# The ring of weight slabs of a two-layer hybrid decoder step has four places in place of five

**Profile.** One profiled execution on the slowest core, in us unless ns is written; L12 is line 12 of the kernel. 1 busy time (PEld: TensorE's weight loads), 2 busy tenths in 40 slices (PEclk: granted clock), 3 DMA queues, 4 the chain that ended last, 5 costly groups with the idle time before them and its releaser, 6 DMA issues. The chain is left out here.

```text
span 2739.0 us, 38182 instructions
## 1 busy us (share of the span) xinstructions
PE 2291.6 (84%) x15208; PEld 1916.8 (70%) x15208; DVE 1477.4 (54%) x1960; ACT 816.2 (30%) x1067; POOL 242.0 (9%) x414
## 2 busy tenths in 40 slices
PE   5998979759569598899889988897594895988997
PEld 5998962414258498899879988523142794988997
DVE  4554552893553655555555545438827526555555
ACT  3333430201121234333443334312001212433334
POOL 1000004243100000000010000133340000000000
PEclk9999985888688599999989999768786976999999
DMA  5443423355200044344444544234460000444443
GB/s 202 173 169 139 163 99 86 121 166 155 62 1 17 18 170 160 133 169 170 171 145 173 179 139 154 88 100 135 126 198 19 1 17 33 185 154 139 164 175 125
DMA packets 119538, 341.85 MB, mean 125 GB/s; under 512 B 18145, under 2 KB 75618, under 8 KB 88002
## 3 DMA queue, kind: packets, MB, share of 16 engines
q1 hardware_dynamic: 98482, 292.56, 30.9%
q0 software_dynamic: 17312, 41.78, 5.1%
q10 hardware_dynamic: 3568, 5.07, 0.5%
HBM read 334.28 MB, written 5.07 MB: 124 GB/s over the span
## 5 line engine op out<-in xcount | busy, mean ns | idle before, releaser
L473 PE MATMUL bank<-arena_r 128*128 128x288 f32 x4176 | 1105.1, 297 | 144.3 <-DVE h_r L1450 70.0
L473 PE MATMUL bank<-arena_r,ring_r 128*128 128x288 f32 (+1 forms) x3472 | 1033.0, 298 | 0.0
L473 PEld LDWEIGHTS bank<-arena_r 128*128 128x128 f32 x4176 | 755.7, 191 | 150.7 <-DVE h_r L1450 73.4
L473 PE MATMUL bank<-h_r,arena_r 128*128 128x288 f32 (+1 forms) x2448 | 731.1, 299 | 0.0
L1445 DVE TENSOR_TENSOR ring_r<-ring,arena_r 128x2048 fp32r<-128x2048 f32 x234 | 529.5, 2288 | 312.4 <-ACT arena_r L1094 290.2
L473 PE MATMUL bank<-arena 128*128 128x128 f32 (+13 forms) x3256 | 596.7, 380 | 80.4 <-DMA arena<-in_k 25.3
L473 PEld LDWEIGHTS bank<-arena_r,ring_r 128*128 128x128 f32 (+1 forms) x3472 | 662.0, 191 | 0.0
L473 PEld LDWEIGHTS bank<-arena 128*32 128x32 f32 (+8 forms) x3256 | 306.2, 167 | 364.5 <-issue 155.5
L1094 ACT ACTIVATE arena_r<-ring 128x2048 fp32r<-128x2048 f32 x234 | 444.3, 1910 | 378.2 <-PE bank L473 377.2
L473 PEld LDWEIGHTS bank<-h_r,arena_r 128*128 128x128 f32 (+1 forms) x2448 | 468.5, 191 | 0.7
L1475 DVE TENSOR_TENSOR arena<-bank,arena 128x288 f32<-128x288 f32 x88 | 40.2, 457 | 272.2 <-PE bank L473 272.2
(11 more groups left out here) (269 smaller groups left out, 1644.9 us busy)
## 6 DMA issues: line engine op xcount, KB each, us to landing
ring<-in_w SPq DMA_DIRECT2D x240, 1024.0 KB, 4.9
arena<-in_k SPq DMA_DIRECT2D x128, 128.0 KB, 3.6
arena<-in_k POOLq DMA_DIRECT2D x128, 128.0 KB, 3.5
arena<-in_v SPq DMA_DIRECT2D x128, 128.0 KB, 3.2
arena<-in_v POOLq DMA_DIRECT2D x128, 128.0 KB, 3.3
arena<-in_ki POOLq DMA_DIRECT2D x128, 32.0 KB, 2.0
arena<-in_ki SPq DMA_DIRECT2D x128, 32.0 KB, 2.0
arena<-in_s POOLq DMA_DIRECT2D x2, 1024.0 KB, 5.2
```

The lines of the kernel that those rows point to most:

```text
L473: state["last"] = nc.tensor.matmul(out, lhsT, rhs, start=start, stop=stop, skip_group_check=True)
```

**Starting point.**

| what | value |
|---|---|
| median of 3 runs | 2745.8 us (2741.73 to 2746.02) |
| the profiled execution | 2740.7 us, span 2739.0 us |
| mean granted clock of TensorE | 0.876 |
| TensorE matmuls busy | 2291.6 us (84%) |
| VectorE busy | 1477.4 us (54%) |
| ScalarE busy | 816.2 us (30%) |
| moved by DMA | 341.85 MB, mean 125 GB/s |
| SyncE queue's wait for TensorE at the slab loads (L394) | 2077.7 us, 216 times |

**Reference program.**

```python
def trunk_layer(x, p, pos, lp, shift0, conv0, wkv0, attn_fn):
    h = rmsnorm(x, lp['ffn1_norm'])
    x = x + 0.5 * swiglu(h, lp['ffn1_wg'], lp['ffn1_wu'], lp['ffn1_wd'])
    h = rmsnorm(x, lp['mix_norm'])
    u = h @ lp['w_in']
    ...
    o_a, shift1, wkv1 = rwkv7_mixer(u_a, shift0, wkv0, lp)
    o_b, conv1 = shortconv_mixer(u_b, conv0, lp['conv_w'])
    ...
    o_c = attn_fn(q, k, v, qi, ki, wi)
    gates = jax.nn.sigmoid(u_g).reshape(B, T, N_BRANCH, D_MODEL)
    merged = (gates[:, :, 0] * (o_a @ lp['w_pa']) + gates[:, :, 1] * (o_b @ lp['w_pb'])
              + gates[:, :, 2] * (o_c @ lp['w_pc']))
    x = x + merged @ lp['w_out']
    h = rmsnorm(x, lp['ffn2_norm'])
    x = x + 0.5 * swiglu(h, lp['ffn2_wg'], lp['ffn2_wu'], lp['ffn2_wd'])
    gate = jax.nn.sigmoid(rmsnorm(x, lp['ple_norm']) @ lp['ple_gate'])
    x = x + gate * (p.astype(x.dtype) @ lp['ple_proj'])
```

**Modification.** The constant `SLOTS` is 4 in place of 5. The ring tile, the place and the semaphore of each slab (`g % SLOTS`), and the points up to which SyncE issues slabs before it goes over to pages (`51 + SLOTS`, `54 + SLOTS`) follow from it. The three places of rounded copies stay. The arena behind the ring in SBUF grows by the 8 KB per partition that the ring gives up, and the page buffers at its end move.

```diff
-SLOTS, SLAB = 5, 2048
+SLOTS, SLAB = 4, 2048
 ROUNDED = 3
```

**Estimate beforehand.** The prediction took TensorE to bound the kernel wherever slabs are used. It added 3 us for late landings in the merges to 2745.8 us, giving about 2749 us, range 2742 to 2759.

**Outcome.** The kernel needs nearly the same time, 0.31% more.

| | before | after |
|---|---|---|
| median | 2745.8 us | 2755.05 us (2750.37 to 2757.01) |
| ratio, 95% interval | | 1.0031 [1.002, 1.0041] |
| span of the profiled execution | 2739.0 us | 2755.3 us |
| mean granted clock | 0.876 | 0.876 |

The kernel is slower by 9.25 us.

The account below looks back on a forecast made before the run.

Parts of the forecast that it names:

- the likeliest case: Whole kernel: time within 0.2% of before, given a chance of 0.57.
- stalls at 16 places of the merges: Merges: handoffs or paired loads 0.7 us dearer stall PE 0.5 to 1 us each, about 2758 us; slower beyond 0.2%: 0.37.
- That the feed-forward parts pay nothing: Feed-forward parts: the load has 6.35 us, takes 4.9 us, and PE needs the slab two slabs later; no cost.
- That in the merge a load, a rounding and a subtraction (9.25 us) just fit: Merge, second slab of a freed pair: 4.9 load, 1.91 rounding, 2.29 subtraction, about 0.15 handoffs, 9.25 us against 9.48.
- The allowance for late landings: About 16 merge places in two layers: perhaps one in seven lands 1.4 us late and costs 1.2 us; 3 us.
- The step that failed: Slab loads one freed place later: judged by when PE needs the slab; second of a merge pair has another 9.48 us.
- That the last stage costs below 1 us in each layer: Final stage of each layer, eight slabs with short ones between: as tight as the merge, below 1 us each.
- The load itself: Load of one slab into the ring: 4.9 us, with landings in the merge from 4.8 to 8.4 us.

Follow-up runs that it names:

- the kernel in which a slab collided with the pages: Ring of five places, loads of slabs 0 to 57 of each layer issued one freed place later, slab 58 behind the page loads: 2754.37 us against 2743.02, ratio 1.0043.

**Why the prediction was right about the range and wrong about the likeliest case.**

The prediction was 2749 us, 3 us over before, with no change beyond 0.2% as the likeliest case and 2742 to 2759 as the range. Measured were 2755.05 us, inside the range, slower by 0.31%. That it lies inside is in part luck: the upper part of the range stood for stalls at 16 places of the merges, these stalls did not come, and the time got there by a wait that the sum did not have.

The main cause of the 9.25 us is the merge, above all its end, where TensorE now waits 14.1 us for the merged sum in place of 11.4. With the loads of slabs 59 to 79 alone (of the 120 of a layer) made late in a ring of five places, the kernel was slower by a ratio of 1.0027, against 1.0031 and 1.005 in two measurements of the real change. With one load in each layer late, that of slab 76, the second of the last pair in the merge, it was 1.0016 (5.5 us). So two loads, one in each layer, make about half of the first measurement and a third of the second. The shares are no better known than that: with every load late except that of slab 76 the ratio was 1.0034 [1.0022, 1.0046], as much as the whole change in the first measurement. No run made all loads late with five places, so an effect of the moved page buffers is not excluded; the loads of the merge, of the attention and of the seam between the layers, each group made late alone, cost 8.2, 1.3 and 1.3 us, the last two not clear of zero.

- **That the feed-forward parts pay nothing** held. A load has 6.35 us until ScalarE could use it and takes 4.9, and the part between the first product and the last sum of each feed-forward part (199.3 us, the last 198.95) lasts the same to 0.01 us in both kernels. With the loads up to the attention late, the ratio was 1.0006 [0.9995, 1.0016], nothing that can be told from zero.
- **That in the merge a load, a rounding and a subtraction (9.25 us) just fit into the 9.48 us between two releases** held as the need of TensorE. The allowance for late landings, 3 us in all, was about right too: up to the last matmul the merges lost 1.7 us in layer 0 and 0.3 in layer 1. In layer 0 the first load of one pair took 6.4 us, and 6.2 us at the same slab in the second profile of the changed kernel; TensorE came 1.6 us late behind it:

```profile
1003.45 1.92 ACT L1094 ACTIVATE arena_r<-ring 128x2048 fp32r<-128x2048 f32 x1 [2.69 <-PE bank L473]
1009.93 1.92 ACT L1094 ACTIVATE arena_r<-ring 128x2048 fp32r<-128x2048 f32 x1 [4.56 <-DMA ring<-in_w]
...
1014.23 0.40 PE L473 MATMUL bank<-arena_r 128*128 128x288 f32 x1 [1.34 <-DVE ring_r L1445]
```

  The slow load repeats: at the same place in the kernel before, the two loads of the pair took 6.3 and 8.3 us too, but nothing waited for them. The way the prediction named for a slower end, 0.5 to 1 us at each of 16 such places and 2758 us in all, did not come about: beside this slab TensorE had no gap above 0.1 us in the merge of layer 0.

- **The step that failed: it priced every late slab by when TensorE needs that slab.** At the end of the merge the second slab of the last freed pair (slab 76 of the layer) is needed by TensorE only two slabs into the output projection, so by that reckoning it had time. But its split stands in the programs of ScalarE and VectorE ahead of the rounding of the merged sum, and TensorE idles until that is done. Before, the second subtraction ended 6.5 us after the release of the two places (1067.44 to 1073.94), after it ended 9.2 us behind it (1071.51 to 1080.73): of the 4.9 us of the load 2.7 came through, and TensorE's wait went from 11.4 to 14.1 us in layer 0 and 14.2 in layer 1. It is also shown the other way round: with four places and that one split moved behind the sum the kernel took 2744.79 us, a ratio of 1.0009 to the kernel before, with a wait of 9.2 us in layer 0 and 10.7 in layer 1, and was only 3.7 us slower than five places with the same move. Rows that showed the place were in the trace of before: ScalarE's rounding of the sum ended a wait of 2.89 us for the subtraction of a slab.
- **A term that was not in the sum: the clock, and how much of it the change costs is not shown.** TensorE starts again at half its clock behind this pause. In layer 0 the spell of half clock lasted 17.1 us in place of 10.2, and the way from the rounding of the sum to the first result grew by 1.0 us; in layer 1 it grew by 0.15. But it differs as much where the wait did not change: from the restart to the first sum it took 4.75 to 6.2 us in nine merges with a wait of 11.4 us, and 5.0 to 6.2 us in eight with a wait of 14 us, and the means, 5.2 and 5.5 us, are 0.3 us apart. The view of busy time by stretches (columns: stretch, its length, busy time of PE, PEld, DVE, ACT and POOL with instructions, granted clock, DMA share, GB/s), after and then before:

```profile
1083.00:1093.00 10.00, 7.40 (x38) 7.41 (x39) 3.67 (x3) 0.97 (x2) 0.00 (x0) 0.62 0.01 2
```

```profile
1080.00:1090.00 10.00, 10.00 (x72) 10.00 (x72) 1.40 (x3) 2.70 (x3) 0.00 (x0) 0.92 0.23 74
```

  After, the matmuls begin at 1085.60, and of the 7.4 us that are left of the stretch most run at the lower level, 1.2 GHz. The Trainium skill, in "TensorE: Matmul & The Clock Gate", section "What's actually happening", calls the throttled state the default, from which activity releases the engine; the trace agrees, with the half clock present at the restart and full clock some us later.

- **That the last stage costs below 1 us in each layer** was too little in layer 0, with the seam to layer 1: 1.5 and 5.3 us in the two profiles of the changed kernel, 2.2 us with only its last five loads and the first five of layer 1 late. With four places this stretch took 57.3, 61.1 and 59.6 us (the last with the split moved); in the five profiles of five places in which its loads were not touched it took 55.8 to 57.0. It is the same oversight. The split (rounding and subtraction) of slab 2 of layer 1 stands ahead of the mark `layer_ready`, which lets GpSimd load the parameters of the layer, for which VectorE's first normalisation waits. Before, then after:

```profile
1380.95 0.59 POOL L431 DMA_DIRECT2D prm<-in_prm  x1 [511.84 <-DVE ring_r L1445]
...
1386.60 0.46 DVE L1453 TENSOR_SCALAR rstd<-bank 128x288 f32<-128x288 f32 x1 [6.25 <-DMA scv<-in_scv]
```

```profile
1388.99 2.29 DVE L1445 TENSOR_TENSOR ring_r<-ring,arena_r 128x2048 fp32r<-128x2048 f32 x1 [1.28 <-ACT arena_r L1094]
...
1391.89 0.59 POOL L431 DMA_DIRECT2D prm<-in_prm  x1 [521.89 <-ACT tmp L1099]
...
1397.58 0.46 DVE L1453 TENSOR_SCALAR rstd<-bank 128x288 f32<-128x288 f32 x1 [6.29 <-DMA scv<-in_scv]
```

  GpSimd starts 0.6 us behind the end of the subtraction in both. From the last sum of the layer to that normalisation it is 11.2 us before and 12.6 us after; the other profiles of five places with these loads untouched have 11.5 to 12.4. The 5.3 us came with slab loads for which ScalarE waited 0.8 to 4.3 us each.

- **The load itself** was sized right: the median is 4.9 us for 1 MB in both kernels. The Trainium skill, in "DMA: Bandwidth & Descriptors", section "Anatomy of one DMA — SWDGE (gpsimd) path", has a fixed part of about 2.0 us in each transfer of GpSimd's path beside the part that grows with the bytes; the rows agree, as the 32 KB loads of the index keys that GpSimd issues take 2.0 us at the median. Those that SyncE issues take 2.0 us as well.

Cut at the same instructions, the profile of the changed kernel is longer than that of before by 5.4 and 3.3 us in the merges, 1.5 us at the seam, 0.6 us in the last stage of layer 1, 1.0 us between the merges and the last stages, −0.6 us at the start, and 2.9 and 2.1 us in the long parts from the first product to the merge, together 16.3. The long parts are not put down to the change. They were 0.0 and −0.7 us when the same kernel was profiled again; over all profiles they lasted 913.2 to 918.1 us where their loads were not touched and 913.5 to 917.0 us where they were late (without the kernel in which a slab collided with the pages). Nor is the 1.0 us, as that part lasted up to 267.5 us with five places too. Without them 10.2 us are left, inside the interval of the ratio, 1.002 to 1.0041 or 5.5 to 11.3 us. What stays open is the size of the last stage and seam, 1.5 to 5.3 us, which rests on how long a few loads take; its ratio alone, 1.0008 [0.9997, 1.002], doesn't clear zero.

**What to carry to other kernels.**

In this kernel a buffer place less cost nothing that could be measured where the load fits into the time between two releases, and more than half of the load's time, 2.7 of 4.9 us, where an in-order engine waits for that load ahead of something else. So don't ask only when the consumer needs the buffer; go through each engine's program and ask what stands behind the wait, above all at the ends of stages, where a prefetch for the next stage sits ahead of the mark that starts it. Moving that one prefetch behind the mark brought four places from a ratio of 1.0031 or more to 1.0009 of the kernel with five. Part of that is what the move gives by itself, as five places with the same move took 0.9993; the price of the fourth place fell from 9 us or more to 3.7.

**What the runs showed of the hardware.**

How long TensorE stays at half its clock behind one and the same pause, here 8.19 us, differs between executions. At the start of the input projection of layer 1 the granted clock was low for 6.8 us before and for 10.2 us after, behind the same work, and the whole part from there on was 1.0 us later. In the third stretch of 3.5 us TensorE, busy throughout, did 25 matmuls at a granted clock of 0.86 before and 17 at 0.52 after:

```profile
1620.00:1623.50 3.50, 3.50 (x25) 3.50 (x24) 0.00 (x0) 0.41 (x1) 0.00 (x0) 0.86 0.02 5
```

```profile
1630.00:1633.50 3.50, 3.50 (x17) 3.50 (x17) 0.00 (x0) 0.00 (x0) 0.00 (x0) 0.52 0.02 5
```

In the eleven profiles the spell at this place was 6.8 us in nine and 10.2 us in two; at the same place of layer 0 it was 6.8 us in eight and 10.2 us in three. The longer spell is worth 1.0 to 1.2 us. The long parts have several spells, and part of the 2 to 4 us by which their length differs between executions is of this kind; how much was not separated.

Of two loads of 1 MB that SyncE issues 0.4 us apart the second is slower. In the merges of the kernel before, a load alone took 4.8 to 5.1 us; of 16 pairs the first took 4.8 to 5.2 us but for two (5.7 and 6.3), and the second 6.9 to 7.3 us in eleven and 8.0 to 8.4 us in five. A load of 1 MB issued amid small ones took 8.3 us in layer 0 and 8.8 in layer 1 in place of 4.9, and the slowest of the 128 KB loads beside it took 6.9 us where the median is 3.3.
